# GpSimd's update of x placed later in both MLPs, with the gate row asked for ahead of it

### Which function is being tuned?

```python
shift, scale, gate = ada_modulation(c, ada_w[layer, 1], ada_b[layer, 1])
h = x * (1.0 + scale) + shift
y = squared_relu_mlp(h, mlp_w1[layer], mlp_w2[layer])    # square(relu(h @ w1)) @ w2
x = layer_norm(DN_ALPHA * x + gate * y, ln_g[layer, 1], ln_b[layer, 1])
```

### Which lines change?

In sub-layers 0 and 2, whose update runs in the MLP that follows, GpSimd waits for one more semaphore count before the update: the last of the four weight tiles of the first quarter of the up projection. The gate row of the next sub-layer is asked for ahead of the update, as soon as the last reader of the old one is done (`rows_ready` of the second tile), and no longer behind it.

```diff
             norms = {(i["s"], i["t"]): i for i in plan if i["kind"] == "ln"}
+            first_up = [i["tile"] for i in plan if i["kind"] == "hidden" and i["c0"] == 4 and i["half"] == 1 and i["buf"] == 0][0::2]
...
+            def gate_bias(s):
+
+                pool.dma_start(gate_row[:, :], R["ada_b"][s // 2, s % 2, 2 * D:3 * D].partition_broadcast(P)).then_inc(gate_in, 16)
+
...
                     pool.wait_ge(product_done, 8)
+                    gate_bias(0)
                 pool.dma_start(g_row[:, :], R["ln_g"][s // 2, s % 2].partition_broadcast(P)).then_inc(row_in, 16)
                 pool.dma_start(b_row[:, :], R["ln_b"][s // 2, s % 2].partition_broadcast(P)).then_inc(row_in, 16)
-                pool.dma_start(gate_row[:, :], R["ada_b"][s // 2, s % 2, 2 * D:3 * D].partition_broadcast(P)).then_inc(gate_in, 16)
                 if s == 3:
                     bias_rows()
                 pool.wait_ge(row_in, 32 * (s + 1))
+                if s < 3:
+                    pool.wait_ge(rows_ready, norms[s, 1]["rows"])
+                    gate_bias(s + 1)
+                if s in (0, 2):
+                    pool.wait_ge(tile_done, first_up[s // 2] + 1)
                 for t in range(0 if s < 3 else 1, T):
```

### What does the profiler show before the change?

The page is one execution under the profiler, slowest core; times in us unless marked ns, Lnnn a source line. Parts: engine busy times, 40 slices in busy tenths (PEclk is TensorE's granted clock), DMA queues, the critical chain, the costliest instruction groups (busy, mean ns, idle before and its releaser), DMA issues.

```text
span 1178.3 us, 14723 instructions
## 1 busy us (share of the span) xinstructions
PE 1023.6 (87%) x5742; PEld 841.2 (71%) x5742; DVE 746.3 (63%) x1143; ACT 514.6 (44%) x815; POOL 82.6 (7%) x53
## 2 busy tenths in 40 slices
PE   4797787999999797998899999969998988797786
PEld 1474555898898566776698988747887767676664
DVE  2464737777877776555676745755546477775464
ACT  1344253442443252554344434335655255556361
POOL 0000000500000040000060000020000000310000
PEclk8897888999999898998999999979999899998897
DMA  9872334669788674332678865624343155440130
GB/s 333 305 285 72 114 137 151 207 229 317 283 288 311 233 250 155 116 105 72 215 240 235 242 198 179 197 89 143 115 135 99 61 172 179 143 143 1 63 107 36
DMA packets 105303, 204.85 MB, mean 174 GB/s; under 512 B 3834, under 2 KB 38100, under 8 KB 105236
## 3 DMA queue, kind: packets, MB, share of 16 engines
q1 hardware_dynamic: 102180, 193.25, 48.6%
q0 software_dynamic: 3056, 10.67, 3.3%
HBM read 202.76 MB, written 1.15 MB: 173 GB/s over the span
## 4 chain that ended last, share of the span: by engine, by line
PE 49%; DVE 21%; DMA 10%; ACT 9%; issue 6%; POOL 3%; SPq 1%; DVEq 0%; ACTq 0%; POOLq 0%
PE bank L1499 10%; PE bank L1500 10%; PE bank L1501 10%; DVE w_lo L1653 6%; ACT w_hi L1178 4%; DMA raw<-in_mlp_w 4%; DMA raw<-in_ada_w 3%; PE bank L1612 3%; PE bank L1553 3%; PE bank L1555 2%; PE bank L1554 2%; PE bank L1574 2%; ACT probs L1354 2%; POOL x L1125 2%; DMA gate_row<-in_ada_b 2%
## 5 line engine op out<-in xcount | busy, mean ns | idle before, releaser
L1653 DVE TENSOR_TENSOR w_lo<-raw,w_hi 128x2048 fp32r<-128x2048 f32 (+2 forms) x134 | 303.7, 2278 | 192.4 <-ACT w_hi L1178 191.6
L1178 ACT ACTIVATE w_hi<-raw 128x2048 fp32r<-128x2048 f32 (+2 forms) x134 | 247.8, 1857 | 187.0 <-PE bank L1501 77.9
L1499 PE MATMUL bank<-w_lo,ht_hi 128*128 128x512 f32 (+1 forms) x544 | 228.5, 420 | 49.4 <-DVE w_lo L1653 27.5
L1500 PE MATMUL bank<-w_hi,ht_hi 128*128 128x512 f32 (+1 forms) x528 | 215.0, 407 | 0.0
L1501 PE MATMUL bank<-w_hi,ht_lo 128*128 128x512 f32 (+1 forms) x528 | 215.0, 407 | 0.0
L1499 PEld LDWEIGHTS bank<-w_lo,ht_hi 128*128 128x128 f32 x544 | 110.1, 202 | 79.2 <-issue 44.5
L1553 PE MATMUL bank<-ht_hi,w_lo 128*128 128x256 f32 x448 | 127.8, 285 | 3.6 <-DVE w_lo L1653 3.6
L1554 PE MATMUL bank<-ht_lo,w_hi 128*128 128x256 f32 x448 | 126.7, 283 | 0.0
L1555 PE MATMUL bank<-ht_hi,w_hi 128*128 128x256 f32 x448 | 126.7, 283 | 0.0
L1501 PEld LDWEIGHTS bank<-w_hi,ht_lo 128*128 128x128 f32 x528 | 105.9, 201 | 23.7
L1500 PEld LDWEIGHTS bank<-w_hi,ht_hi 128*128 128x128 f32 x528 | 106.7, 202 | 21.2 <-issue 0.2
(11 more groups left out here) (222 smaller groups left out, 1362.2 us busy)
## 6 DMA issues: line engine op xcount, KB each, us to landing
raw<-in_mlp_w SPq DMA_DIRECT2D x64, 1024.0 KB, 5.8
raw<-in_ada_w SPq DMA_DIRECT2D x48, 1024.0 KB, 5.5
raw<-in_a_w_in SPq DMA_DIRECT2D x16, 1024.0 KB, 5.2
raw<-in_c_w_in SPq DMA_DIRECT2D x12, 1024.0 KB, 5.8
raw<-in_b_w_in SPq DMA_DIRECT2D x10, 1024.0 KB, 5.0
raw<-in_ple_w_gate SPq DMA_DIRECT2D x8, 1024.0 KB, 5.0
raw<-in_ab_w_in SPq DMA_DIRECT2D x4, 1024.0 KB, 11.2
raw<-in_ab_w_out SPq DMA_DIRECT2D x4, 1024.0 KB, 5.4
```

What stands on the lines that cost most here:

```text
L1178: nc.scalar.activation(split_parts(n)[0], raw_tile(t), ACT.Copy).then_inc(high_done, 1)
L1499: nc.tensor.matmul(dst, a_hi[:, c, rows], lo[:, k, :], start=it["first"] and k == 0, stop=False)
L1500: nc.tensor.matmul(dst, a_hi[:, c, rows], hi[:, k, :], start=False, stop=False)
L1653: nc.vector.tensor_tensor(lo, raw_tile(split[n]), hi.bitcast(F32), ALU.subtract).then_inc(low_done, 1)
```

### How fast was the old version?

| what | value |
|---|---|
| median time | 1179.41 us |
| the profiled execution's own time | 1180.33 us |
| its span | 1178.3 us |
| TensorE matmul busy | 1023.6 us (87%) |
| VectorE busy | 746.3 us (63%) |
| ScalarE busy | 514.6 us (44%) |
| GpSimd busy | 82.6 us (7%) |
| mean DMA rate | 174 GB/s |

### What was expected?

The prediction took TensorE to hold the end, busy almost without a break from the start of the up projection. Sum: 1179.4 - 2.0 + 0.2, about 1177.6 us, range 1172 to 1183 us.

### What happened to the run time?

Change in run time: +0.58%.

The changed kernel took 1185.05 us (median of 6 runs, 1181.84 to 1188.05) against 1181.02 us for the kernel before, measured in the same series. Two of the six runs of the kernel before took 2401.9 and 3733.2 us, with no cause on record; they count in that median and are left out of the ratio. It is 1.0058, with a 95% interval of 1.0031 to 1.0084: the change made the kernel slower by about 6.8 us (0.0058 x 1181), somewhere between 3.7 and 9.9 us. The profiled execution took 1184.83 us with a span of 1182.8 us, 4.5 us more than before.

The account below looks back on a forecast made before the run.

Parts of the forecast that it names:

- The step on the gate row: Up projection, both MLPs: gate row asked for about 24 us earlier, so TensorE's waits of 0.9 + 1.1 = 2.0 us go.
- the second term of the sum: Second hidden tile and gate addition: GpSimd's update stretches VectorE some 5 us per MLP, mostly paid by freed time; 0.2 us lost.
- The strongest way to the other side: Both MLPs: delayed update stretches exactly the operations TensorE waits for next, all 5 us show in each; about 1187 us.
- The bias table: Second MLP: its transfers move back to about where the table is computed, 649.95 us; counted as nothing.

### Why was the prediction wrong?

The prediction was 1177.6 us, in a range of 1172 to 1183 us: 2.0 us gained by the gate row's earlier request, 0.2 us lost by the delayed update. The kernel took 1185.05 us, 0.58% more than before (95% interval 0.31% to 0.84%). The trace bears the gain out. The loss, put at 0.2 us, was some 7 to 8 us: 7.3 us between the medians of the whole change and of the early request alone, 8.4 us between their ratios to the kernel before, and 7.6 us by TensorE's matmuls at the two places.

**The main cause.** The delay moved GpSimd's update of x, four operations of 2.5 to 2.7 us each, beneath the four short VectorE operations that evict the second hidden tile. Each of them waited until a GpSimd operation had ended, so the four took 10.26 us instead of 2.41 us, 7.85 us more. The gate addition and the next weight halves stand behind them in VectorE's order, and TensorE stands behind a weight half. With the same kernel and the update emptied to one column, the four took 2.44 us, TensorE's wait was gone, and the time was 1176.15 us (0.9974 of before, 0.9952 to 0.9996).

**The step on the gate row held.** VectorE's wait for the gate row, 4.2 us in the kernel before, went as forecast. With the early request alone, and the update in its old place, the kernel took 1177.75 us (0.9987 of before, 0.9971 to 1.0004), and TensorE's waits of 0.9 and 1.1 us on a weight half were gone in both MLPs. The time alone does not separate this gain from none; TensorE's matmuls behind the two places came 1.14 and 1.32 us sooner.

**The step that failed is the second term of the sum**, "some 5 us" of stretching of which "perhaps 0.2 us" would show. It has two errors.

The first is the size of the stretching. The 5 us were read off the kernel before, where three of the update's four operations ran beside weight halves of 2.29 us. There VectorE and GpSimd take turns and GpSimd does part of the waiting (its operations took 4.3 to 4.5 us there, against 2.5 to 2.7 us after). GpSimd's timeline of the kernel before, 195 to 262 us, the first and the last of the four:

```profile
218.33 4.29 POOL L1125 TENSOR_TENSOR x<-u,g_row 128x1024 f32<-128x1024 f32 x1 [180.98 <-DVE ht_lo L1658]
...
231.54 2.74 POOL L1128 TENSOR_TENSOR x<-x,b_row 128x1024 f32<-128x1024 f32 x1
```

Beside operations of 0.43 to 0.69 us it is VectorE that waits, once for each operation. The kernel before already showed it: of its 5.4 us of stretching, 3.2 us fell on two short operations of the first hidden tile, the squaring (1.83 instead of 0.69 us) and the cast (2.53 instead of 0.43 us), and after the move four such operations stood beside the update. The freed time was 4.20 us of the gate row's wait, and the second tile's eviction also began 2.6 us sooner, as the first tile's was no longer stretched: 6.8 us against 7.85 us. VectorE was about 1 us later than before instead of 4 us sooner, and TensorE's waits grew from 0.9 and 1.1 us to 1.9 and 2.3 us. When the GpSimd operations were cut into four pieces each, with the same total of elements, the stretching of those four fell to 1.39 us and the time to 1178.08 us (0.9984 of before, 0.9970 to 0.9998). So it is the length of one GpSimd operation that counts.

The Trainium skill says in "SBUF — State Buffer", section "SBUF: two separate sides", that GpSimd and a VectorE operation with two SBUF inputs, or in a 2-port mode, take a shared pair of ports as an exclusive lock for a whole instruction, and the loser waits. The trace agrees: the operations of this eviction that read SBUF end 0.3 to 0.6 us behind a GpSimd operation, and the one that reads PSUM keeps its 0.68 us.

The second error is a term that the sum didn't have. Behind the longer waits the granted clock of TensorE fell to half, 1.2 GHz, for 3.4 us, and cost 1.5 us in each MLP; behind the waits of 0.9 and 1.1 us in the kernel before it had stayed at 1.00. With the update delayed in the second MLP alone, the wait of 2.3 us and the clock's fall were there in that MLP alone, at this place. Why the clock falls behind just these waits stays open (see the last section).

**The strongest way to the other side**, that the stretched operations would be those that TensorE waits for, with about 1187 us, is what happened in kind, and the range left it out. That its time came so near is in part luck: it let 5 us of stretching show in full in each MLP, whereas of 7.85 us all but about 1 us was paid by freed time, and the half clock added 1.5 us that it didn't have. It was more likely than the prediction took it to be: the same rows that gave the 5 us also showed that the second eviction, the gate addition and the weight halves form one queue on VectorE.

**The bias table** of the second MLP, whose transfers moved back, was counted as nothing, and that held: the changed kernel shows no wait for them.

Against the kernel before, the trace accounts for 5.2 us (added waiting 2.2, clock 3.0) of a measured 6.8 us, whose interval is 3.7 to 9.9 us; the rest is not placed. The first MLP's delay was not run alone.

### What carries over to other kernels?

Before moving GpSimd work beside VectorE, look at what runs there: a chain of short SBUF operations can lose about one GpSimd operation for each of its members (here 7.85 us over four, beside GpSimd operations of 2.5 to 2.7 us), while a long one loses about one at most (a weight half took 3.94 instead of 2.29 us). Where the work must run beside such a chain, cut the GpSimd operations to about the length of VectorE's (here to pieces of which most took 0.7 to 1.3 us). And when a change may lengthen TensorE's wait, reckon with a fall of the granted clock behind it as well, since here 2.2 us of added waiting came with 3.0 us of loss at half clock.

### What did the runs show of the hardware?

The clock's fall was not expected. TensorE stood still for 2.18 us from matmul start to matmul start in the first MLP of the changed kernel (249.12 to 251.30 us), ran 1.3 us at full clock, and then 3.4 us at half. In the second MLP it stood still for 2.6 us (618.62 to 621.20 us) and went on at half clock at once. Pauses of 1.21 and 1.38 us at the same places in the kernel before drew no fall. At this place the fall came behind each of the three longer waits (two in the changed kernel, one with the delay in the second MLP alone) and in none of the nine first quarters without one.

The length of the pause does not settle it. Later in the changed kernel TensorE stood idle for 2.05 us, also for a weight half, and the granted clock is 1.00 from 304.5 to 352 us:

```profile
335.14 0.35 PE L1563 MATMUL bank<-ht_hi,w_lo 128*128 128x256 f32 x1 [2.05 <-DVE w_lo L1663]
```

And in the kernel before the clock fell to half at 357 us (0.57 from 357 to 361 us) though TensorE had been busy for 16.34 of the 17 us ahead of it. "TensorE: Matmul & The Clock Gate" of the Trainium skill, section "What's actually happening", states it as a gate on the array's clock that follows how busy the engine has lately been; the order of the pause and the fall at 249 to 256 us agrees with that; the fall at 357 us has no long pause ahead of it.
